# A decoder step with experts: PE's loops split by kind of expert, half of the token gather moved into the first expert's second quarter, router weights as the stationary side, norms by chunk

## The chip, the core and the metric

The kernel runs on one core of a Trainium2 chip. Its engines are TensorE (PE, with its weight loads shown apart as PEld), VectorE (DVE), ScalarE (ACT), GpSimd (POOL) and SyncE (SP, which here only issues DMAs). The metric is the time of one execution in device microseconds (us).

## The reference

Two layers for a prompt of 256 tokens and a sample group of 8 x 4 tokens, 288 in all, of width 1024. Layer 0 (attention, RWKV and a dense SwiGLU) is not touched but for its second norm. Layer 1 is a pooling mixer and a mixture of eight experts of which each token uses two:

```python
def modulate(x, g, shift, scale):
    return rms_norm(x, g) * (1 + scale) + shift

def moe_ffn(h, router_w, router_b, wg, wu, wd):
    logits = jnp.einsum('btd,de->bte', h, router_w).astype(f32) + router_b
    top_v, top_i = lax.top_k(logits, TOP_K)
    gates = jax.nn.softmax(top_v, axis=-1)
    combine = jnp.einsum('btk,btke->bte', gates, jax.nn.one_hot(top_i, N_EXPERTS))
    y = jnp.zeros(h.shape, f32)
    for e in range(N_EXPERTS):
        y = y + combine[..., e:e + 1] * swiglu(h, wg[e], wu[e], wd[e])
    return y
```

Each expert has an inner width of 3584; its three float32 matrices are 44 MB, so the eight are 352 MB.

## The kernel before

Activations lie transposed, eight chunks of 128 features by 288 tokens (`xT`, `hT`). There are four norms, numbered 0 to 3. Each ends in a root on ACT (`inverse_root`, L1857: Ln, then Exp). In `mean_of` (L2214) DVE then multiplies all of `xT` by it in one instruction (L2220), and `modulated` (L2225) applies gain and shift: two instructions for the samples (L2228, L2229), then one for each chunk of the prompt (L2232). Every instruction of L2232 raises `h_ready`, on which PE waits chunk by chunk.

Norm 2 stands ahead of the pooling mixer. While DVE and POOL work on it, PE makes the last six pieces of the conditioning (`ada` and `fold`): for each piece eight products into a bank, ACT's copy of the bank (L1838), eight small products from that copy. PE's program has the mixer's products (`pool0` to `pool7`) and the mean square of norm 3 behind these pieces.

After norm 3 comes the router. PE holds a chunk of 128 tokens as the stationary side and streams the eight columns of the router's weights past it (`route`, 24 products), then transposes `hT` back to rows of tokens (24 transposes, L1806), then ranks the tokens (`rank`), makes the gate rows and transposes `xT` (L1827). DVE finds the top two, numbers the tokens (`moe_number`, L985) and writes the plan of work (`moe_plan`, L999). The gather (`moe_gather`, L621) is a product with a 0/1 matrix. It sorts the tokens by expert into `xall`, in two halves of 288 places, each of 24 products into eight banks which ACT and DVE copy out. DVE's order is: plan, the second half's 0/1 matrices, the first half's copies. PE begins with the experts when both halves are out (`moe_tensor`, L930).

The experts run as items of a loop that every engine has in its program. An item's word in the plan says whether it has a heavy expert (up to 144 or up to 176 tokens, two bodies of code, `heavy_round`, L685), a light one (at most 64 tokens, `light_round`, L636) or both. An item goes in four rounds, one for each quarter of the inner width, heavy before light. In this input item 0 is light alone, items 1 to 3 are a heavy and a light expert each (item 1 of the wider body, 2 and 3 of the narrower), item 4 is light alone; the others are empty. After an item's rounds `heavy_rows` (L725) transposes the heavy sums.

PE's code of this loop stands in this order: head of the item (reads the plan's word), head of the round with three waits, wide heavy body, narrow heavy body, light body, end of the round, the two forms of `heavy_rows`, end of the item. So a round jumps over the bodies that it doesn't run.

SP loads the weights of a round as six DMAs (`moe_round`, L903: gate, up and down, each in a part of 4 and one of 3 columns of 128) into a ring that holds one round. It issues each one when PE has used the same place in the round before. Item 0's round 0 is loaded during the router.

## Time and profile before

| | |
|---|---|
| time, median of 3 runs | 1818.53 us (1818.48 to 1818.73) |
| the profiled execution's own time | 1820.28 us |
| its span | 1818.40 us, mean granted clock 0.956 |
| PE busy / DVE / ACT / POOL | 1672.1 / 357.4 / 229.9 / 91.4 us |
| moved by DMA | 480.19 MB, 264 GB/s over the span |
| gather (first half) begins | 739.84 us |
| first round of item 0 begins on PE | 775.91 us |
| item 1, 2, 3, 4 begin on PE | 879.93, 1176.23, 1430.19, 1685.86 us |

The span goes from the first to the last instruction; the times of the runs lie within 0.2 us of it, that of the profiled execution 1.9 us above it. Busy time alone doesn't say what bounds a stage: PE is busy nearly all the time from 950 us on, while in item 0 and item 4 it waits for weights.

### The profile page before, as it was taken

How to read it: one execution, taken by the hardware profiler on the slowest of the kernel's cores; microseconds unless marked ns; L12 is line 12 of the kernel's file. 1: busy time of each engine (PE TensorE's matmuls, PEld its weight loads, DVE VectorE, ACT ScalarE, POOL GpSimd, SP SyncE). 2: the span in 40 equal slices, each digit the busy share in tenths (PEclk: the TensorE clock that was granted, in tenths of full speed). 3: DMA queues.
4: the chain of work that ended last, by engine and by line, in shares of the span. 5: the costliest groups of instructions: out<-in, count | busy, mean ns of one | idle time of the engine just before them, and what ended most of it. 6: DMA issues, size and time to landing. Idle time of an engine off the chain costs nothing.

```text
span 1818.4 us, 28152 instructions
## 1 busy us (share of the span) xinstructions
PE 1672.1 (92%) x11184; PEld 1229.0 (68%) x11185; DVE 357.4 (20%) x752; ACT 229.9 (13%) x458; POOL 91.4 (5%) x142
## 2 busy tenths in 40 slices
PE   5999899889999998887999999999999999999873
PEld 3677676667777765632769788688779778876321
DVE  2225753520111137600000000100000000001002
ACT  2114333210000012200100000100000100000001
POOL 5000420100000004000000000000000000000001
PEclk8999899799999998898999999999999999999987
DMA  9762234742653467079968879899999989999994
GB/s 337 260 239 93 86 94 98 244 153 93 231 185 139 162 231 255 2 274 387 393 241 328 325 266 336 317 316 386 349 340 368 345 317 342 384 349 339 394 387 178
DMA packets 234962, 480.19 MB, mean 264 GB/s; under 512 B 16319, under 2 KB 90435, under 8 KB 234755
## 3 DMA queue, kind: packets, MB, share of 16 engines
q1 hardware_dynamic: 229259, 470.47, 72.0%
q0 software_dynamic: 4080, 5.44, 1.0%
q10 hardware_dynamic: 1552, 3.28, 0.5%
q8 instruction: 52, 0.85, 0.2%
q14 instruction: 19, 0.16, 0.0%
HBM read 472.13 MB, written 7.38 MB: 264 GB/s over the span
## 4 chain that ended last, share of the span: by engine, by line
PE 80%; DMA 6%; DVE 5%; SPq 4%; issue 2%; ACT 1%; ACTq 0%; DVEq 0%
PE bank L1128 79%; DMA ring<-in_moe_w_up 5%; SPq L2821 1%; SPq L2828 1%; SPq L2803 1%; SPq L2813 1%; DMA ring<-in_w_in 1%; DVE wide L2220 0%; DVE wide L2645 0%; DMA ring<-in_state_rwkv 0%; PE bank L734 0%; PE bank L1322 0%; DVE wide L2236 0%; DVE ring L2503 0%; ACT other L767 0%
## 5 line engine op out<-in xcount | busy, mean ns | idle before, releaser
L1128 PE MATMUL bank<-wide,ring 128*128 128x144 f32 (+4 forms) x4560 | 688.1, 318 | 16.8 <-issue 7.1
L1128 PEld LDWEIGHTS bank<-wide,ring 128*128 128x128 f32 (+2 forms) x4560 | 609.4, 184 | 100.5 <-issue 31.5
L1128 PE MATMUL bank<-ring 128*64 128x512 f32 (+4 forms) x1824 | 296.3, 480 | 40.1 <-DMA ring<-in_moe_w_up 26.8
L1128 PE MATMUL bank<-other,ring 128*128 128x144 f32 (+3 forms) x1760 | 269.4, 321 | 0.0
L1128 PEld LDWEIGHTS bank<-other,ring 128*128 128x128 f32 (+1 forms) x1760 | 245.6, 187 | 23.2 <-issue 4.2
L1128 PEld LDWEIGHTS bank<-ring 128*64 128x64 f32 (+2 forms) x1824 | 120.5, 150 | 196.5 <-issue 187.7
L1128 PE MATMUL bank<-ring,other 128*64 128x512 f32 x560 | 128.0, 596 | 8.4 <-ACT other L767 8.4
L840 DVE TENSOR_TENSOR other<-other,bank 64x512 f32<-64x512 f32 (+1 forms) x40 | 24.5, 612 | 441.9 <-ACT other L764 441.9
L1128 PEld LDWEIGHTS bank<-ring,other 128*64 128x64 f32 x560 | 38.4, 137 | 75.4 <-issue 64.3
L858 DVE TENSOR_TENSOR other<-other,bank 128x288 f32<-128x288 f32 (+3 forms) x48 | 20.9, 436 | 339.2 <-PE bank L1128 313.1
L1128 PEld LDWEIGHTS bank<-const,other 64*128 64x128 f32 (+3 forms) x624 | 54.9, 166 | 36.6 <-issue 30.3
L764 ACT ACTIVATE other<-bank 64x512 f32<-64x512 f32 (+1 forms) x40 | 21.6, 540 | 394.5 <-PE bank L1128 382.6
L1128 PE MATMUL bank<-const,other 64*128 64x64 f32 (+4 forms) x624 | 62.4, 264 | 0.9 <-DVE other L840 0.6
L777 ACT ACTIVATE other<-bank 128x288 f32<-128x288 f32 (+3 forms) x48 | 18.9, 396 | 350.1 <-PE bank L1128 331.5
L1838 ACT ACTIVATE other<-bank 128x512 f32<-128x512 f32 (+6 forms) x71 | 35.5, 527 | 154.1 <-PE bank L1128 128.3
L1128 PE MATMUL bank<-ring,silucT 128*32 128x512 f32 x384 | 48.9, 637 | 5.7 <-DMA ring<-in_ada_w 5.7
L2782 POOL TENSOR_TENSOR small<-const 128x1 f32<-128x1 f32 x1 | 0.2, 192 | 1061.5 <-DMA expert_rows<-ring 1061.5
L2598 DVE TENSOR_TENSOR other<-other,bank 128x288 f32<-128x288 f32 x22 | 10.0, 454 | 163.5 <-PE bank L1128 163.5
L2119 ACT ACTIVATE other<-bank 128x288 f32<-128x288 f32 x22 | 9.0, 410 | 214.6 <-PE bank L1128 214.6
L767 ACT ACTIVATE other<-bank 128x256 f32<-128x256 f32 (+1 forms) x40 | 14.3, 357 | 157.1 <-PE bank L1128 157.1
L1128 PE MATMUL bank<-other 128*128 128x288 f32 (+3 forms) x128 | 31.9, 426 | 2.2 <-DVE wide L1095 1.1
L1128 PE MATMUL bank<-wide,const 128*128 128x288 f32 (+1 forms) x82 | 26.3, 461 | 6.4 <-DVE wide L2236 2.4
(364 smaller groups left out, 848.2 us busy)
## 6 DMA issues: line engine op xcount, KB each, us to landing
ring<-in_moe_w_gate SPq DMA_DIRECT2D x32, 2048.0 KB, 8.4
ring<-in_moe_w_up SPq DMA_DIRECT2D x32, 2048.0 KB, 12.8
ring<-in_moe_w_down SPq DMA_DIRECT2D x32, 2048.0 KB, 16.7
ring<-in_ada_w SPq DMA_DIRECT2D x24, 2048.0 KB, 10.5
ring<-in_moe_w_gate SPq DMA_DIRECT2D x32, 1536.0 KB, 11.1
ring<-in_moe_w_up SPq DMA_DIRECT2D x32, 1536.0 KB, 14.8
ring<-in_moe_w_down SPq DMA_DIRECT2D x32, 1536.0 KB, 16.5
ring<-in_w_in SPq DMA_DIRECT2D x5, 2048.0 KB, 9.1
```

Of the source, the lines that this page charges most:

```text
L764: act.activation(sg[0:HALF, part, 0:P * n], B[part][HALF:P, 0:P * n], ACT.Silu).then_inc(s("moe_silu"), 2)
L767: act.activation(eaT_few[:, j0:j0 + n, :], B[TURN + part][:, 0:n * HALF].rearrange("p (j q) -> p j q", j=n), ACT.Copy).then_inc(s("moe_sil ...
L777: act.activation(sg[:, p % 2, 0:w], B[2 * (p % 2)][:, 0:w], ACT.Silu).then_inc(s("moe_silu"), 3 if p == 3 else 1)
L840: dve.tensor_tensor(ea[0:HALF, part, 0:P * n], sg[0:HALF, part, 0:P * n], B[part][0:HALF, 0:P * n], ALU.mult)\
L858: dve.tensor_tensor(eaT[:, 2 * p:2 * p + n, 0:k], sg[:, p % 2, 0:n * k].rearrange("p (c q) -> p c q", c=n), B[2 * (p % 2) + 1][:, 0:n * k] ...
L1128: return pe.matmul(out, lhsT, rhs, start=start, stop=stop, skip_group_check=True)
L1838: me.give(act.activation(out, in_, ACT.Copy), sem)
L2598: do(TT(ffact[:, i % 2, n % 4, :], ffsilu[:, n % 2, :], banks[f"up{n}"][:, 0:N], ALU.mult), s("act_ready"))
L2803: sp.dma_start(dst, src).then_inc(s(f"slot{place_of(g)}"), 16)
L2813: sp.dma_start(dst, src).then_inc(s("small_loaded"), 16)
L2821: return sp.value_load(pages[0:1, NPG * q + j:NPG * q + j + 1], min_val=0, max_val=a["cache_fox_k"].shape[1] - 1)
L2828: sp.dma_start(dst, src).then_inc(s(sem), 16)
```

## The change

Four things are changed.

1. **Norms 1 to 3 by chunk.** The multiplication of all of `xT` by the root is gone. The samples' gain comes ahead of the root; after it come two short instructions for the samples and then, for each chunk, one instruction on DVE with gain and root together (`h_scaled`) and one on ACT that adds the shift (`shifted`, raises `h_ready`). Norm 0 stays.
2. **The router.** The weights, padded with zeros to 32 columns, are the stationary side and all 288 tokens stream past, chunk c into the group of 32 partitions c mod 4 of one bank. DVE copies the four partial sums out (`router_part`), three products with the constant `fold` add them up and turn them to rows of tokens. Of the transposes (`rows_of_h`) one stands between, three behind, and two behind the ranking.
3. **The second half of the gather** (`gather_rest`) stands in the second round of item 0, chunk by chunk through banks 0 to 3, behind the wait for the end of the first round. Its 0/1 matrices and `moe_rows` are made by DVE after the first half's copies and the clearing of the sums' banks.
4. **PE's loops.** The question of the kind is asked once for each item, and each kind has its own loop of rounds: light alone, wide heavy with light, narrow heavy with light. The second half of the gather stands in each of the three, behind a test of the round's number.

```diff
         def moe_gather(pe, mm):
             B = banks.tiles
-            for part in range(2):
+            for blk, (_, w) in enumerate(BLK):
+                pe.wait_ge(s("hot_ready"), blk + 1)
+                for c in range(DC):
+                    last = mm(B[c][:, 0:N], htok[0:w, blk, P * c:P * (c + 1)], hot[0:w, 0, blk, :], blk == 0, blk == 2)
+                    if blk == 2:
+                        last.then_inc(s("gather_mm"), 1)
+                    elif blk == 0 and c < 4:
+                        last.then_inc(s(("moe_down", "moe_turn", "moe_gate", "moe_up")[c]), 2)
+
+        def gather_rest(pe, mm):
+
+            B = banks.tiles
+            pe.wait_ge(*after("moe_act", 5))
+            pe.wait_ge(s("hot_ready"), 6)
+            for c in range(DC):
+                if c >= 4:
+                    pe.wait_ge(s("all_dve" if c % 2 else "all_act"), 4 + (c - 4) // 2 + 1)
                 for blk, (_, w) in enumerate(BLK):
-                    pe.wait_ge(s("hot_ready"), 3 * part + blk + 1)
-                    for c in range(DC):
-                        if part and blk == 0:
-                            pe.wait_ge(s("all_dve" if c % 2 else "all_act"), c // 2 + 1)
-                        last = mm(B[c][:, 0:N], htok[0:w, blk, P * c:P * (c + 1)], hot[0:w, part, blk, :], blk == 0, blk == 2)
-                        if blk == 2:
-                            last.then_inc(s("gather_mm"), 1)
-                        elif part == 0 and blk == 0 and c < 4:
-                            last.then_inc(s(("moe_down", "moe_turn", "moe_gate", "moe_up")[c]), 2)
+                    last = mm(B[c % 4][:, 0:N], htok[0:w, blk, P * c:P * (c + 1)], hot[0:w, 1, blk, :], blk == 0, blk == 2)
+                last.then_inc(s("gather_mm"), 1)
+            for sem in ("all_act", "all_dve"):
+                pe.wait_ge(s(sem), DC)
...
                     with act.Fori(0, ROUNDS) as r:
                         first = act.snap(ROUNDS * x + r, min_val=0, max_val=ROUNDS * ITEMS)
                         R = act.snap(first + r * both, min_val=0, max_val=ROUNDS * ITEMS)
+                        quarter = act.snap(ROUNDS * i + r, min_val=0, max_val=ROUNDS * ITEMS)
+                        with act.If(quarter == 1):
+                            for dst, src in gathered(act, 1, 0):
+                                act.activation(dst, src, ACT.Copy).then_inc(s("all_act"), 1)
+                            act.wait_ge(s("all_act"), DC)
+                            act.wait_ge(s("all_dve"), DC)
...
             with pe.Fori(0, ITEMS) as i:
                 held, many, light, both, x, heavy = slot_of_plan(pe, i)
-                with pe.If(held + light > 0):
+                def heavy_item(k):
                     with pe.Fori(0, ROUNDS) as r:
                         first = pe.snap(ROUNDS * x + r, min_val=0, max_val=ROUNDS * ITEMS)
-                        pe.wait_ge(s("xe_ready"), 2 * i + 2)
-                        pe.wait_ge(*after("out_act", 3 * heavy))
-                        pe.wait_ge(*after("out_dve", 3 * heavy))
                         turn = pe.snap(first + r * both, min_val=0, max_val=ROUNDS * ITEMS)
-                        with pe.If(held > 0):
-                            by_kind(pe, many, lambda k: heavy_round(pe, mm, turn, k, heavy))
+                        quarter = pe.snap(ROUNDS * i + r, min_val=0, max_val=ROUNDS * ITEMS)
+                        with pe.If(quarter == 1):
+                            gather_rest(pe, mm)
+                        heavy_round(pe, mm, turn, k, heavy)
                         with pe.If(light > 0):
                             light_round(pe, mm, turn + both)
-                    with pe.If(held > 0):
-                        by_kind(pe, many, lambda k: heavy_rows(pe, k, heavy, ROUNDS * x + ROUNDS + ROUNDS * both))
+                    heavy_rows(pe, k, heavy, ROUNDS * x + ROUNDS + ROUNDS * both)
+
+                with pe.If(held + light > 0):
+                    pe.wait_ge(s("xe_ready"), 2 * i + 2)
+                    pe.wait_ge(*after("out_act", 3 * heavy))
+                    pe.wait_ge(*after("out_dve", 3 * heavy))
+                    with pe.If(held < 1):
+                        with pe.Fori(0, ROUNDS) as r:
+                            turn = pe.snap(ROUNDS * x + r, min_val=0, max_val=ROUNDS * ITEMS)
+                            quarter = pe.snap(ROUNDS * i + r, min_val=0, max_val=ROUNDS * ITEMS)
+                            with pe.If(quarter == 1):
+                                gather_rest(pe, mm)
+                            light_round(pe, mm, turn)
+                    with pe.Else():
+                        by_kind(pe, many, heavy_item)
...
             for c in range(odd, DC, 2):
                 engine.wait_ge(s("gather_mm"), DC * part + c + 1)
-                yield xall[:, c, N * part:N * (part + 1)], banks.tiles[c][:, 0:N]
+                yield xall[:, c, N * part:N * (part + 1)], banks.tiles[c % 4 if part else c][:, 0:N]
...
             moe_plan(dve, do)
-            do(dve.tensor_scalar(slot_hi, slot_at, -float(N), None, ALU.add))
-            moe_hot(dve, do, 1)
-            for part in range(2):
-                for dst, src in gathered(dve, part, 1):
-                    dve.tensor_copy(dst, src).then_inc(s("all_dve"), 1)
-                if part == 0:
-                    moe_rows(dve, do)
-            dve.wait_ge(s("all_act"), DC)
-            dve.wait_ge(s("all_dve"), DC)
+            for dst, src in gathered(dve, 0, 1):
+                dve.tensor_copy(dst, src).then_inc(s("all_dve"), 1)
+            dve.wait_ge(s("all_act"), DC // 2)
+            dve.wait_ge(s("all_dve"), DC // 2)
             for i in range(4):
                 m = dve.memset(banks.tiles[ACC + i][:, :], 0.0)
             m.then_inc(s("acc_zero"), 1)
+            do(dve.tensor_scalar(slot_hi, slot_at, -float(N), None, ALU.add))
+            moe_hot(dve, do, 1)
+            moe_rows(dve, do)
             vector_items(dve)
...
-            b = banks.open(pe, "route", (s("logits"), 3))
-            for blk, (t0, w) in enumerate(BLK):
-                for c in range(DC):
-                    if blk == 0:
-                        pe.wait_ge(s("h_ready"), 3 * DC + c + 1)
-                    last = mm(b[0:w, NE * blk:NE * (blk + 1)], hT[:, c, t0:t0 + w], routerw[:, c, :], c == 0, c == DC - 1)
...
+            b = banks.open(pe, "route", once("part_copied"))
+            for c in range(DC):
+                pe.wait_ge(s("h_ready"), 3 * DC + c + 1)
+                last = mm(b[32 * (c % 4):32 * (c % 4) + 32, 0:N], routerw[:, c, :], hT[:, c, :], c < 4, c >= 4)
             last.then_inc(once.give("route_mm"), 1)
-            for n in range(6):
+
+            def rows_of_h(n):
                 t0, w = BLK[n // 2]
                 b = banks.open(pe, f"ht{n}", (s("htok_ready"), n + 1))
                 for c in range(4):
                     last = pe.transpose(b[0:w, P * c:P * (c + 1)], hT[:, 4 * (n % 2) + c, t0:t0 + w], ident)
                 last.then_inc(s("ht_mm"), 1)
+
+            rows_of_h(0)
+            pe.wait_ge(*once("part_copied"))
+            b = banks.open(pe, "logit", (s("logits"), 3))
+            for blk, (t0, w) in enumerate(BLK):
+                last = mm(b[0:w, NE * blk:NE * (blk + 1)], router_part[:, t0:t0 + w], K("fold")[:, 0:NE], True, True)
+            last.then_inc(once.give("logit_mm"), 1)
+            for n in range(1, 4):
+                rows_of_h(n)
...
             last.then_inc(once.give("rank_mm"), 1)
+            rows_of_h(4)
+            rows_of_h(5)
...
+            def shifted(i):
+
+                shift = modT[i // 2][:, 24 * (i % 2):24 * (i % 2) + 8, :]
+                for c in range(DC):
+                    act.wait_ge(s("h_scaled"), DC * (i - 1) + c + 1)
+                    v = hT[:, c, 0:NP]
+                    me.give(act.activation(v, v, ACT.Identity, bias=shift[:, c, 0:1]), s("h_ready"))
...
             root(2)
+            shifted(2)
             for half in range(2):
                 act.wait_ge(s("pb_mm"), half + 1)
...
+                if i:
+                    hs = by_seq(hT[:, :, NP:N])
+                    do(TT(hs, by_seq(xT[:, :, NP:N]), spread(gainT[i][:, :, 1:9], 3, NT), ALU.mult))
                 dve.wait_ge(s("rooted"), i + 1)
-                do(TT(hT[:, :, :], xT[:, :, :], spread(rstd[:, :], 1, DC), ALU.mult))
+                if i == 0:
+                    do(TT(hT[:, :, :], xT[:, :, :], spread(rstd[:, :], 1, DC), ALU.mult))
...
-                do(TT(hs, hs, spread(gainT[i][:, :, 1:9], 3, NT), ALU.mult))
+                if i:
+                    do(TT(hT[:, :, NP:N], hT[:, :, NP:N], spread(rstd[:, NP:N], 1, DC), ALU.mult))
+                else:
+                    do(TT(hs, hs, spread(gainT[i][:, :, 1:9], 3, NT), ALU.mult))
                 do(TT(hs, hs, spread(mod(i, 0)[:, :, 1:9], 3, NT), ALU.add))
                 for c in range(DC):
                     v = hT[:, c, 0:NP]
+                    if i:
+                        me.give(STT(v, xT[:, c, 0:NP], gainT[i][:, c, 0:1], rstd[:, 0:NP], ALU.mult, ALU.mult), s("h_scaled"))
+                        continue
                     me.give(TS(v, v, gainT[i][:, c, 0:1], mod(i, 0)[:, c, 0:1], ALU.mult, ALU.add), s("h_ready"))
...
             dve.wait_ge(*once("route_mm"))
+            do(dve.tensor_copy(router_part, banks["route"][:, 0:N]), once.give("part_copied"))
+            dve.wait_ge(*once("logit_mm"))
             for blk, (_, w) in enumerate(BLK):
-                me.give(TT(logit[0:w, blk, :], banks["route"][0:w, NE * blk:NE * (blk + 1)], routerb[0:w, :], ALU.add), s("logits"))
+                me.give(TT(logit[0:w, blk, :], banks["logit"][0:w, NE * blk:NE * (blk + 1)], routerb[0:w, :], ALU.add), s("logits"))
```

The "..." also stand for DVE's like test of the round's number, for ACT's part of the first gather, for the two other calls of `shifted`, and for the clearing of the router's padded weights by POOL at the start, on which SP waits once. In the diff, `gathered`'s second half takes its banks as c mod 4.

How it moves instructions. First PE, from the mean square of norm 3 to the experts, before:

```order
L1128 MATMUL bank<-const,modT 128x128 x8
L1128 MATMUL bank<-routerw,wide 128x8 x16
L1128 MATMUL bank<-routerw,wide 32x8 x8
L1806 MATMUL bank<-const,wide 128x128 x16
L1806 MATMUL bank<-const,wide 32x128 x8
L1128 MATMUL bank<-low,const 128x8 x3
L1128 MATMUL bank<-low,const 32x8 x3
L1128 MATMUL bank<-low,const 128x8 x3
L1128 MATMUL bank<-const,silucT 32x128 x8
L1827 MATMUL bank<-const,wide 128x128 x16
L1827 MATMUL bank<-const,wide 32x128 x8
L1128 MATMUL bank<-other 128x288 x48
```

and in the changed kernel (the `low,const` rows are the ranking, `other` is the gather):

```order
L1156 MATMUL bank<-wide,routerw 32x288 x8
L1833 MATMUL bank<-const,wide 128x128 x4
L1156 MATMUL bank<-const,wide 128x8 x2
L1156 MATMUL bank<-const,wide 32x8
L1833 MATMUL bank<-const,wide 128x128 x12
L1156 MATMUL bank<-low,const 128x8 x3
L1156 MATMUL bank<-low,const 32x8 x3
L1156 MATMUL bank<-low,const 128x8 x3
L1833 MATMUL bank<-const,wide 32x128 x8
L1156 MATMUL bank<-const,silucT 32x128 x8
L1865 MATMUL bank<-const,wide 128x128 x16
L1156 MATMUL bank<-other 128x288 x24
```

Eight wide products and three narrow ones stand for the 24, eight transposes moved behind the ranking, and 24 of the gather's 48 products are gone from here. Second ACT, at the root of norm 2, before:

```order
L1859 ACTIVATE rstd<-rstd 128x288
L1860 ACT_TABLE_LOAD
L1860 ACTIVATE rstd<-rstd 128x288
L2128 ACTIVATE other<-bank 128x32x15 x2
L1838 ACTIVATE other<-bank 128x512 x4
```

and now:

```order
L1897 ACTIVATE rstd<-rstd 128x288
L1898 ACT_TABLE_LOAD
L1898 ACTIVATE rstd<-rstd 128x288
L1910 ACTIVATE wide<-wide,modT 128x256 x8
L2176 ACTIVATE other<-bank 128x32x15 x2
L1876 ACTIVATE other<-bank 128x512 x4
```

The eight shifts moved in ahead of the copies of the pooling state and of the four `ada` copies for which PE waits. Third PE in the loop of items, from the gather to the first round, before:

```order
L1128 MATMUL bank<-other 128x288 x48
L937 UNCONDITIONAL_BRANCH
L937 ISA
L740 TENSOR_LOAD ring
L740 ISA x2
L940 REGISTER_ALU x4
L940 COMPARE_AND_BRANCH
L941 UNCONDITIONAL_BRANCH
L941 ISA
L944 REGISTER_ALU x2
L944 ISA
L947 COMPARE_AND_BRANCH
```

where the last branch goes over both heavy bodies (168 products each) to the light one; and now, from the item's test of the kind on:

```order
L978 COMPARE_AND_BRANCH
L979 UNCONDITIONAL_BRANCH
L979 ISA
L982 COMPARE_AND_BRANCH
L1156 MATMUL bank<-other 128x288 x24
L982 UNCONDITIONAL_BRANCH
L684 REGISTER_ALU x2
L684 ISA
L685 ISA
L1156 MATMUL bank<-ring 64x512 x16
L1156 MATMUL bank<-ring 64x384 x12
```

The light body follows the item's head at once, with the second half of the gather between, and the two heavy loops, each with a light body of its own, stand behind it. The loop of items now has 599 products (three gathers of 24, three light bodies of 53, two heavy ones of 168 and two `heavy_rows` of 16 transposes); before it had 421.

## Rows read from the trace of the kernel before

**Rows 1.** The page: chain that ended last, by engine; DMA queue of the program's code.

```profile
PE 80%; DMA 6%; DVE 5%; SPq 4%; issue 2%; ACT 1%; ACTq 0%; DVEq 0%
...
q8 instruction: 52, 0.85, 0.2%
```

**Rows 2.** Chain in order of time, norm 1 (start us, us, what).

```profile
391.86 2.57 DVE wide L2220
...
395.94 4.18 PE bank L1128 x8
```

**Rows 3.** Timeline (start, us, engine, line, operation, [idle before]): DVE and ACT on one chunk.

```profile
663.78 4.13 DVE L2236 SCALAR_TENSOR_TENSOR wide<-wide,modT 128x256 f32<-128x256 f32 x8
...
715.55 0.40 ACT L2147 ACTIVATE silucT<-modT 128x256 f32<-128x256 f32 x1
```

**Rows 4.** Timeline, norm 2 to the mean of norm 3.

```profile
681.40 2.56 DVE L2220 TENSOR_TENSOR wide<-wide,rstd 128x2304 f32<-128x2304 f32 x1 [2.33 <-ACT rstd L1860]
...
682.10 0.60 ACT L1838 ACTIVATE other<-bank 128x512 f32<-128x512 f32 x1
...
682.84 1.93 PE L1128 MATMUL bank<-const,other 128*128 128x9 f32 x16
...
696.42 2.19 PE L1128 MATMUL bank<-wide,other 128*128 128x288 f32 x8
...
712.96 0.46 DVE L2216 TENSOR_SCALAR rstd<-bank 128x288 f32<-128x288 f32 x1 [1.27 <-PE bank L1128]
```

**Rows 5.** Timeline, norm 3 to the ranking and the gather's inputs.

```profile
715.75 2.56 DVE L2220 TENSOR_TENSOR wide<-wide,rstd 128x2304 f32<-128x2304 f32 x1 [1.42 <-ACT rstd L1860]
...
719.82 7.92 PE L1128 MATMUL bank<-routerw,wide 128*128 128x8 f32 x48 [3.88 <-DVE wide L2232]
...
727.67 4.73 PE L1806 MATMUL bank<-const,wide 128*128 128x128 f32 x24
...
732.24 1.96 PE L1128 MATMUL bank<-low,const 128*128 128x8 f32 x18
...
736.11 3.63 ACT L1838 ACTIVATE other<-bank 32x512 f32<-32x512 f32 x7 [0.29 <-PE bank L1128]
```

**Rows 6.** Timeline: products of four groups of 32 columns, 512 wide.

```profile
562.05 1.92 PE L1128 MATMUL bank<-ring,silucT 128*32 128x512 f32 x16
```

**Rows 7.** Stretches: us, busy PE, PEld, DVE, ACT, POOL, granted clock, DMA share, GB/s.

```profile
720.00:728.00 8.00, 8.00 (x50) 7.95 (x51) 2.09 (x8) 0.00 (x0) 0.00 (x0) 0.50 0.02 8
...
769.00:776.00 7.00, 0.09 (x2) 0.12 (x4) 1.87 (x4) 0.00 (x0) 0.00 (x0) 0.51 0.03 7
```

**Rows 8.** Timeline: the gather's two halves, and the first round of item 0.

```profile
739.84 13.35 PE L1128 MATMUL bank<-other 128*128 128x288 f32 x50 [1.00 <-issue]
...
754.34 13.85 PE L1128 MATMUL bank<-other 128*128 128x288 f32 x46 [1.15 <-DVE wide L1095]
...
775.91 12.66 PE L1128 MATMUL bank<-ring 128*64 128x512 f32 x56 [7.72 <-issue]
```

**Rows 9.** Timeline, item 0: SP's first issue, PE's second round.

```profile
784.76 0.37 SPq L921 DMA_DIRECT2D ring<-in_moe_w_gate  x1
...
798.33 7.04 PE L1128 MATMUL bank<-ring 128*64 128x512 f32 x32
```

**Rows 10.** Chain in order of time, item 0's waits for weights, and the borders of items.

```profile
805.84 20.32 DMA ring<-in_moe_w_up
...
835.96 18.44 DMA ring<-in_moe_w_up
...
878.33 1.60 issue
...
930.31 3.48 issue
...
954.85 70.73 PE bank L1128 x442
...
1174.83 1.41 issue
```

37 lines of the change are left out of this document (21 added, 16 removed).

## The prediction

> **What bounds the kernel now.** Read the chain of work first: PE carries 80% of it, DVE 5%, waits for weights 6% [rows 1]. So a step counts when it stands between two pieces of PE's work, and the places are the short stretches in which PE isn't the one that is waited for. In order of time these are norm 1, from the root to the first product [rows 2]; norm 2, where PE works through the conditioning while DVE makes the mixer's inputs [rows 4]; norm 3, router, ranking and gather [rows 5, 8]; item 0, whose third and fourth rounds wait some 20 us each for weights [rows 10]; then the items with a heavy expert, where PE runs without a gap (442 records in 70.73 us); and the borders between items. There, look at "issue", time in which PE waited for nothing that the profile shows.
>
> **Norm 1: -2.1.** Before, the first product starts 4.1 us after the root [rows 2]. Now two short DVE instructions (0.9), one chunk on DVE (4.13 / 8 = 0.52) and one on ACT (0.40 and a handover of 0.1) [rows 3] come first: about 2.0. Chunks then come each 0.52 us; a product of 288 columns takes as long (two records of 2.19 / 8 [rows 4]), so the stream hides them. Nothing on ACT waits behind. Bounds 0 and -2.8.
>
> **Norm 2: +4.5.** DVE's chain gets shorter by half a microsecond, but ACT's program now has the eight shifts ahead of the `ada` copies. The first copy ran at 682.10 [rows 4]. Now ACT follows DVE through 681.4 + 0.9 + 8 x 0.52 + 0.5 = 687.0, copies the pooling state (1.0) and comes to `ada` at 688.0, 5.9 us late. PE's small products at 682.84 wait for that copy, and everything behind them is in order on PE: the remaining pieces and then the mixer's products, which began at 696.42 as soon as the last piece was done. They begin at 702.3 at best; four times 2.19 brings 711.0; the mean square's eight products behind them, no longer spread between DVE's residuals, take 4.4 (0.55 each). That is 715.4 against 712.96: +2.4. A PE that has idled 5.9 us also comes back at the lower of its clock levels: of 769 to 776, an idle stretch, the granted clock was 0.51 [rows 7]. About 4.5 us more for the work that then runs at half speed is the other end, by estimate: +6.9. If the cover held after all, -0.6. I take the middle of the two likely ends, 4.5.
>
> **Router to gather: -2.4.** The last chunk is ready at 715.75 + 0.9 + 4.1 + 0.5 = 721.3; that was no later before, since the router's products began at 719.82 and went on for 7.92 [rows 5], bound by their weight loads (PEld 7.95 of 8.00 us [rows 7]). They become eight of 288 columns in four groups; 16 records of 512 columns in such groups took 1.92 [rows 6], so after the last chunk about 1.0 is left even at the clock of 0.50 that stood there [rows 7]. Then a copy of 288 columns (0.5) and three narrow products (0.9) are new: the logits come at about 723.7 instead of 727.7. DVE's top two follow; PE has 16 transposes instead of 24 ahead of the ranking (4.73 / 24 = 0.2 each), which so starts near 727 instead of 732.24. But the eight transposes that moved behind it, the gate rows, the 24 transposes of `xT` and ACT's copies of them (until 739.74 [rows 5]) still stand ahead of the gather, and PE does more of them at the lower clock. Of the 5 us I keep 2.4; bounds 0 and -5.
>
> **Gather to the first round: -20.0.** From the gather's start to round 0 were 36.1 us (739.84 to 775.91 [rows 8]). Now the first half stays, 48 records at 13.35 / 50 = 12.8, with DVE's last copy 0.5 (the plan is done by then; DVE no longer makes the second half's matrices first). The second half, 13.85 with the wait ahead of it, is gone. The entry to round 0 was 7.72: in it a copy of 0.5, about 2.8 for the plan's word, tests and waits (1.4 to 1.6 of it is seen at other borders [rows 10], the rest is my estimate), and 4.4 that I read as the fetch of the light body's code, since the branch goes over 336 products; in 769 to 776 DMA moved 7 GB/s, some 49 KB, when no data was due [rows 7]. Now that body follows at once: 12.8 + 0.5 + 2.8 = 16.1.
>
> **The second half in round 1: +7.1.** PE's round 0 takes 22.4 us (775.91 to 798.33). Then it waits 1.0 for DVE's sum, makes the 24 products (12.8) and waits 1.0 for the copies, so round 1 starts 37.2 after round 0, uses its first weights for 7.0 [rows 9], and only then are round 2's issued, at 44.2. Round 1's own weights have landed by about 40, so the queue runs dry. From a dry queue the first weights of the next round but one landed 41.4 later (784.76 to 826.16 [rows 9, 10]): round 3 can start at 85.6, before at 78.5 (854.40). A third of the gain goes back here.
>
> **Heavy to light: -3.5.** In item 1's first round PE lost 3.48 us between the heavy and the light body, with all data there [rows 10]; now the light body follows without a branch.
>
> So far: -2.1 + 4.5 - 2.4 - 20.0 + 7.1 - 3.5 = -16.4.
>
> **The borders: +29.** Code is fetched in pieces: 52 in this execution, 16.4 KB each [rows 1]. The 3.48 is the telling row. The light body had run in four rounds until 877, and at 930, after 168 other products, its code had to be fetched again. Only when a loop's pieces have all come in order does it run without this (954.85: heavy and light in one, and 1.41 at the border at 1174.83 [rows 10]). The loop of items had 421 products then; it has 599 now. PE goes at each border to the end of the loop, behind both heavy bodies, back to the head, on to the kind's body, and over the 24 products of the gather. Each place that isn't at hand costs 3.5 (930) to 4.4 us (768), and PE is the bound there, so nothing hides it. I count one at the border of items 0 and 1 (1.5 hidden by ACT's taking of tokens): 2.9; two at the next (end and head): 8.8; three at the next (head, body, the piece behind the test): 13.2; one at the last, partly hidden by the wait for weights that follows: 3.0; and 1.5 for the lower clock after such pauses. Sum 29.4. Bounds 0 (all stays at hand) and four at each heavy border.
>
> The Trainium skill (Runtime: NRT & Kernel Launch, Instruction fetch mechanics) states that PE holds 2048 instructions in blocks of 256 and that a taken branch out of what is held stops for a fetch. With four instructions to a product (two to a transpose), the loop before fits by that figure and the loop after doesn't. By that rule, the trace agrees: pieces of 16.4 KB, and no pause in later items before. If more were held than it says, the sum would be the first rival's.
>
> **The sum.** -16.4 + 29.4 = +13.0. Against the span of 1818.4 that is 1831.4; the profiled execution itself took 1820.3 and would take 1833; the runs' median stands at 1818.5, so 1831.5.
>
> **Rivals.**
> - *The loop stays at hand* (chance 0.18). Each piece of code, once fetched, is kept, so the borders cost the first visit alone, 2.9: -16.4 + 2.9 = -13.5, so 1805. For it: rounds follow each other without a gap, 442 records in one [rows 10]. Against it: the 3.48. The point from which the change loses is the fourth fetch in all (16.4 / 4.4 = 3.7).
> - *One fetch at each border* (0.10): -16.4 + 2.9 + 4.4 + 4.4 = -4.7, so 1814.
> - *Norm 2's wait is covered and the borders cost half* (0.07), if ACT's shifts end before PE needs the copies: -16.4 - 5.1 + 14.7 = -6.8, so 1812. Covered with full borders it is 1826, inside the forecast.
> - *Four at each heavy border* (0.08): -16.4 + 2.9 + 17.6 + 17.6 + 4.4 = +26, so 1845.
>
> **How the numbers follow.** The forecast, slower by the borders, has the rest, 0.57, with 1822 to 1838 as its own range. A measurement of this kernel can tell 0.2%, 3.6 us, from no change. Faster: all of the first rival, two thirds of the second and more than half of the third, 0.29. Slower: the last rival and nine tenths of the forecast, 0.59. The same: what is left, 0.12. The range reaches to the first rival's time and nearly to the last one's, and leaves out a tenth at each end: 1804 to 1843.
>
> **What would show it.** Round 0 of item 0 starts near 756 (+-4) with an idle of about 3 us instead of 7.72; the mixer's products start after 702; round 3 of item 0 starts near 841; no pause between heavy and light in item 1; and between items 1 and 2, and 2 and 3, the chain shows 8 us and more of "issue" where 1.41 stood. If these borders still read 1.4, the forecast is wrong and the first rival holds. If round 0 starts no earlier than 765, the router part is wrong.

## The result, and the profile after

The changed kernel takes 1856.59 us (median of 4 runs, 1854.65 to 1857.84) against 1818.63 for the kernel before (4 runs, 1818.48 to 1819.54): 1.0207 times as long, 95% interval 1.0189 to 1.0224. The prediction was 1831.5 with a range of 1804 to 1843. The direction was right, the time lies 25 us above the forecast and 14 above the range. The profiled execution took 1857.79 us, its span is 1855.9.

The table follows the lead of the changed kernel over the kernel before through the program, from the start times that the chains of work of both show. Negative is earlier. The middle column adds up the prediction's terms to the same place.

| place | before | after | lead predicted | lead measured |
|---|---|---|---|---|
| round 0 of item 0 | 775.91 | 755.26 | -20.0 | -20.7 |
| round 3 of item 0 | 854.53 | 845.38 | -12.9 | -9.2 |
| item 1 | 879.93 | 876.86 | -10.0 | -3.1 |
| item 1, second round | 954.85 | 947.34 | -13.5 | -7.5 |
| item 2 | 1176.23 | 1186.16 | -4.7 | +9.9 |
| item 3 | 1430.19 | 1459.74 | +8.5 | +29.6 |
| item 4 | 1685.86 | 1724.95 | +11.5 | +39.1 |
| end of the span | 1818.40 | 1855.9 | +13.0 | +37.5 |

So up to round 0 the sum held to within a microsecond (its terms are gone through one by one below). A few microseconds went wrong in item 0, and the rest at the four borders of items.

The chain of work of the changed kernel, in order of time (start us, us, what). First norms 2 and 3, router and gather, which answer [rows 4, 5, 8]:

```profile
679.43 2.79 ACT wide L1910 x7
...
683.63 0.49 ACT other L1876
...
714.23 0.47 DVE rstd L2265
...
719.11 3.37 PE bank L1156 x16
...
738.35 12.09 PE bank L1156 x48
...
753.39 1.87 issue
755.26 19.13 PE bank L1156 x94
```

ACT's shifts (L1910) stand ahead of its copy for the conditioning (683.63), the router's products take 3.37 us instead of 7.92, and PE stands idle for 4.85 us between the gather's first half and round 0 (750.4 to 755.3), the last 1.87 of them issue on the chain, where it stood idle for 7.72 before. Then item 0 and the borders, from the same chain (they answer [rows 8 and 10]):

```profile
778.51 14.84 PE bank L1156 x48
...
845.38 20.15 PE bank L1156 x94
...
870.00 6.86 issue
876.86 70.07 PE bank L1156 x430
```

```profile
1167.13 19.03 issue
...
1441.21 18.53 issue
...
1714.55 10.40 issue
```

778.51 is the second half of the gather. The 430 records at 876.86 are a heavy and a light body in one stretch, without the 3.48 us that stood between them before. The four rows of issue are the borders: 6.86, 19.03, 18.53 and 10.40 us where the kernel before had 1.60, 1.41, 1.41 and 1.46. That is 48.9 us more, and the prediction had 27.9 for them and 1.5 for the clock. The queue of the program's code, from the page of the changed kernel, against 52 pieces in [rows 1]:

```profile
q8 instruction: 68, 1.11, 0.3%
```

And from the view of DMA queues, four single microseconds of the pause from 1167.13 to 1186.16: 1168 to 1169, 1174 to 1175, 1181 to 1182 and 1185 to 1186 us (packets, MB, share of the engines). In the other microseconds of the pause no code moved:

```profile
q8 instruction: 1, 0.02, 7.1%
...
q8 instruction: 2, 0.03, 22.5%
...
q8 instruction: 1, 0.02, 6.2%
...
q8 instruction: 2, 0.03, 20.4%
```

Six pieces of code come in this one pause, and they come in four goes, not at once. In half microseconds the goes begin at 1168.0, 1174.0, 1181.5 and 1185.0, so there are gaps of 6.0, 7.5 and 3.5 us between them. The last gap is the short one, and by then the weights' queue had run out (139 GB/s and less from 1182 on, 360 and more before). The pause from 1441 has four goes as well, at 1442.5, 1448.0, 1454.0 and 1459.0. The kernel before fetched nothing at this border (1170 to 1178 us).

### The profile page after: what moved, and what is told of

The parts are those of the page before. It is cut to its first block, busy times and chain, and to the rows that moved or that the text cites. A ratio compares the mean times of both kernels' runs of the same rounds, so it can differ in the third digit from the quotient of the medians.

```text
span 1855.9 us, 27999 instructions
## 1 busy us (share of the span) xinstructions
PE 1672.8 (90%) x11158; PEld 1224.6 (66%) x11159; DVE 354.5 (19%) x753; ACT 239.9 (13%) x482; POOL 89.8 (5%) x143
## 4 chain that ended last, share of the span: by engine, by line
PE 83%; DMA 5%; issue 4%; DVE 3%; SPq 3%; ACT 2%; ACTq 1%; DVEq 0%
PE bank L1156 81%; DMA ring<-in_moe_w_up 3%; DMA ring<-in_ada_w 1%; SPq L2884 1%; SPq L2891 1%; SPq L2865 0%; DMA ring<-in_state_rwkv 0%; PE bank L746 0%; PE bank L1350 0%; ACT other L779 0%; ACT L1898 0%; DVE ring L2562 0%; SPq L2915 0%; ACTq L752 0%; ACT wide L1910 0%
## 5 line engine op out<-in xcount | busy, mean ns | idle before, releaser
L1156 PE MATMUL bank<-ring,silucT 128*32 128x512 f32 x384 | 53.1, 685 | 5.8 <-DMA ring<-in_ada_w 5.8
L1156 PEld LDWEIGHTS bank<-ring,silucT 128*32 128x32 f32 x384 | 11.4, 119 | 30.0 <-issue 23.8
## 6 DMA issues: line engine op xcount, KB each, us to landing
ring<-in_moe_w_up SPq DMA_DIRECT2D x32, 2048.0 KB, 12.8
```

What stands on the lines that cost most here:

```text
L1156: return pe.matmul(out, lhsT, rhs, start=start, stop=stop, skip_group_check=True)
```

## The experiments

In all runs the time of the kernel before, measured beside them, was 1818.1 to 1818.7 us. Lengths of code are counted from the program: four instructions for a product (two matmuls and two weight loads; the 24 products of the gather's first half left 48 records on PE), two for a transpose (24 left 24 records), one for the rest. A piece is counted as 256 instructions, 16.4 KB [rows 1]. "Dead products" are products behind a test that is never true.

### What makes the borders slow: four runs

**One loop**: the change without its fourth part.

```diff
-                def heavy_item(k):
...
-                    with pe.If(held < 1):
-                        with pe.Fori(0, ROUNDS) as r:
...
+                    with pe.Fori(0, ROUNDS) as r:
...
+                        with pe.If(quarter == 1):
+                            gather_rest(pe, mm)
+                        with pe.If(held > 0):
+                            by_kind(pe, many, lambda k: heavy_round(pe, mm, turn, k, heavy))
                         with pe.If(light > 0):
                             light_round(pe, mm, turn + both)
```

> The changed kernel with PE's loops put back as they were: one loop of rounds with both heavy bodies and the light body once each, the gather's second half once, behind its test. PE's loop is 1,816 instructions by count (four for a product, two for a transpose) instead of 2,461; before it was 1,715. Theory (the borders of the changed kernel pay for code that has to be fetched again): the four borders go back to about 1.5 us each, which takes away 5.3 + 17.6 + 17.1 + 8.9 us and 3.1 us of slower work behind them, and the fetch between heavy and light in item 1 comes back (+3.5 to +4.4): 1856.6 - 52 + 4 = 1808.6, up to 1815 if one more fetch falls on a border, since the loop starts at another place of a 16.4 KB piece. Rival (the pause is made by what stands at the borders: the test of the quarter, the waits of the gather's second half): these are still there, 1845 to 1857, with 15 us and more of issue at the borders of items 1, 2 and 3.

Measured 1963.49 us, 1.0801 (1.0783 to 1.0819): neither. The chain shows no slow border at items 1 and 2, but from item 2 on a pause in every round:

```profile
1239.62 17.18 issue
1256.80 61.12 PE bank L1147 x430
...
1321.90 17.42 issue
```

The code queue on its page:

```profile
q8 instruction: 118, 1.93, 0.4%
```

118 pieces of code instead of 68, though this loop is shorter by 645 instructions than the changed kernel's. In the 82 us from 1236 to 1318, one round, nine pieces came, and the whole loop is 7.1 pieces long. So the cause of the theory was right, fetches of code, but "the loop is too long" can't be all of it.

**Loops by kind alone**, in the kernel before (the same lines the other way round, without `gather_rest`).

> The kernel before with loops by kind alone: gather, router and norms as before, no second half in the loop. PE's loop is 2,158 instructions by count. Theory of the prediction (over 2,048 instructions the loop doesn't fit, and each border pays as in the changed kernel): 1818.6 + 52 - 4 = 1866. Theory of pieces (PE holds eight pieces of 256 instructions and always fetches the piece behind the running one; which piece is lost depends on the order of visits): one fetch on the path at each of the borders 0 to 1, 1 to 2 and 2 to 3, at about 6 us under a full weight queue, and 4 us less between heavy and light: 1818.6 + 18 - 4 = 1832. Rival (loops by kind cost nothing by themselves): 1814. The Trainium skill (Runtime: NRT & Kernel Launch, Instruction fetch mechanics) states 2048 instructions in blocks of 256 for PE.

Measured 1846.77 us, 1.0160 (1.0143 to 1.0177), 64 pieces: between the 1832 and the 1866 of the two theories, and on neither. Its borders in the chain:

```profile
873.17 6.23 issue
...
1170.20 7.72 issue
...
1432.11 17.96 issue
...
1704.71 6.78 issue
```

By the length of the pauses that is one fetch at three borders and three at one, where the theory of pieces had one at three and none at the last. The loops by kind cost 28 us with nothing else changed, and the borders slow down without any test of the quarter and without the gather's waits. The rival that put it on these falls.

**Dead code in the loop of before**: products behind a test that is never true, at the end of the loop of items.

```diff
                     with pe.If(held > 0):
                         by_kind(pe, many, lambda k: heavy_rows(pe, k, heavy, ROUNDS * x + ROUNDS + ROUNDS * both))
+                with pe.If(heavy > 14):
+                    for c in range(60):
+                        mm(banks.tiles[c % 4][:, 0:P], ident, ident, True, True)
```

> The kernel before, with 60 products that are never run (behind a test that is never true) at the end of the loop of items: 1,959 instructions, from 40.01 to 47.66 in pieces of 256, so on eight pieces, and the piece behind the last one is the ninth. Nothing else differs. By size alone (under 2,048 instructions it fits): 1818.6 to 1820, borders of 1.4 us. Theory of pieces (the piece behind the running one takes a place as well, so the head of the loop is lost): nothing until the border of items 1 and 2, then two or three fetches on the path at 2 to 3 (12 to 18 us) and one at 3 to 4 (6): 1836 to 1843, and some 14 pieces more than the 52 of before.

> The kernel before, with 178 products that are never run at the end of the loop of items: 2,431 instructions, nearly the length of the changed kernel's loop (2,461), with none of its changes. If the length of the loop's code makes the borders slow: three fetches on the path at 1 to 2 and at 2 to 3, one or two at 0 to 1 and at 3 to 4, so 1818.6 + 6 + 17.5 + 17.5 + 9 = 1868. If the pauses come from the loops by kind, the tests of the quarter or the gather's waits, none of which is here: 1818.6 to 1820.

With 60: 1839.12 us, 1.0117 (1.0100 to 1.0134), 66 pieces. With 178: 1862.85 us, 1.0248 (1.0231 to 1.0265), 70 pieces. The slowest borders in their chains, with 60 (2 to 3, 3 to 4), then with 178 (1 to 2, 2 to 3, 3 to 4):

```profile
1427.37 15.13 issue
...
1697.31 9.17 issue
```

```profile
1177.92 7.99 issue
...
1440.66 19.85 issue
...
1716.52 15.19 issue
```

Code that never runs makes the borders of the kernel before nearly as slow, in sum, as the change does: 44 us with about the length of the changed kernel's loop. Which border pays differs: 1 to 2 took 7.99 us here, against the three fetches that were expected and the 19.03 of the changed kernel. And 60 products that keep the loop under 2,048 instructions already cost 20, where size alone said nothing.

### Does the place count? The dead code ahead of the loop

Three runs of the kernel before with its loop untouched and 50, 56 or 64 dead products ahead of it.

```diff
             pe.wait_ge(*once("planned"))
+            word = pe.value_load(plan[0:1, 0:1], min_val=0, max_val=4095)
+            with pe.If(word > 4000):
+                for c in range(56):
+                    mm(banks.tiles[c % 4][:, 0:P], ident, ident, True, True)
```

> The kernel before, its loop untouched (1,715 instructions), with 56 products that are never run ahead of the loop, behind a test. So the loop's code only lies at another place: from 40.91 to 47.61 in pieces of 256 instructions instead of from 40.01 to 46.71. By size nothing changes: 1818.6 to 1821. Theory of pieces with the place counted in (eight pieces are held, the one behind the running piece is always brought in, and a piece counts as entered some 30 instructions before its end, as the run with one loop needs it): head, bodies and end of a round now stand on nine pieces where they stood on eight, so each round of items 2 and 3 fetches them all again, as in the run with one loop, where eight pauses of 17.2 to 18.1 us stood: 1818.6 + 8 x 17.4 - 3 = 1955, within 1935 to 1970, and some 118 + 10 pieces instead of 52.

> The same with 64 products that are never run: eight more than in the run with 56, and the loop moved by just over one whole piece, from 41.03 to 47.73. Theory of pieces with the place: as the kernel before, 1818.6 to 1820, with 53 pieces, borders of 1.4 us. If dead code ahead of the loop cost by itself, or the more the more it is: above the run with 56.

> As the runs with 56 and 64 products that are never run ahead of the loop of the kernel before, now with 50. Theory of pieces, mended: with the program taken to lie 34 instructions further than counted until now and no reading ahead, one rule gives the number of pieces of eight of the nine kernels so far to within one (52, 68, 118, 64, 66, 53, 53, 53; the ninth, with 178 dead products at the loop's end, comes out four too high). By it, 50 is the one place between 48 and 64 where a round of items 2 and 3 (its head, narrow body, light body, end) stands on nine pieces: 1818.6 + 8 x 17.4 - 3 = 1955 (1935 to 1970), 118 to 121 pieces. If the place doesn't matter, as the run with 56 seemed to say: 1818 to 1823, 53 pieces.

With 56: 1822.05 us (1.0019, 1.0010 to 1.0029), 53 pieces. With 64: 1819.89 us (1.0010, 1.0000 to 1.0021), 53 pieces. With 50: 1849.32 us (1.0171, 1.0149 to 1.0193), 68 pieces. The runs with 56 and with 50 missed their expectations, the first wholly, the second in size: not every round fetches again, but 15 more pieces come than with 56. Two borders are slow that take 1.4 in the kernel before and the other two, and one pause stands within item 3 (1506.33), where those have none. From its chain:

```profile
1429.52 11.50 issue
...
1506.33 5.32 issue
...
1704.73 11.56 issue
```

So the place counts by itself: the same loop, the same instructions run, 24 instructions of code that never runs more or fewer, and 27 us between the two. The expectations from here on use a "mended rule" of eight pieces, with one number set from these runs, by how much the program lies further on than counted. It gives the number of pieces to within one for eight of the first nine programs (the changed kernel's 68 and the run with one loop's 118 among them) and four too many for the run with 178 dead products. Beforehand it was right for two of the later programs (49 and 53) and said one piece fewer than the changed kernel's for a third, which fetched the same 68; for the run with 50 it was wrong (118 to 121 instead of 68). Its working is not shown here, so it is a guess: that the place counts is shown, where the limits lie is open.

The Trainium skill (Runtime: NRT & Kernel Launch, Instruction fetch mechanics) gives PE 2048 instructions in blocks of 256, which makes the eight pieces; it also says that prefetch is purely sequential and that only a window of two pages escapes a fetch after a jump. With that the trace doesn't agree. From 1170 to 1690 us the kernel before ran items 2 and 3, eight rounds with jumps over whole bodies, and its code queue moved this:

```profile
q8 instruction: 4, 0.07, 0.0%
```

### What one fetch costs

**Quiet**: the changed kernel, its weights of items 1 to 4 loaded only in their first chunk.

```diff
-                sp.dma_start(moe_tile(kind, part), src).then_inc(loaded(kind, part), 16)
+                dst = moe_tile(kind, part)
+                if not isinstance(R, int):
+                    dst, src = dst[:, 0:1, :], src[:, 0:1, :]
+                sp.dma_start(dst, src).then_inc(loaded(kind, part), 16)
```

> The changed kernel with the code of PE untouched; the weights of items 1 to 4 are loaded only in their first chunk of 128 rows (an eighth of gate and up, a quarter or a third of down), so the rest of the products work on old weights. What the borders cost when the weight queue isn't full: if a fetch of code takes longer behind weights (6 us between dependent fetches there, against 3.5 to 4.4 us in the stretches of the kernel before that the prediction read), the borders of items 1 and 2, and 2 and 3, fall from 19.0 and 18.5 us of issue to 10.5 to 13; if the price doesn't hang on the queue and only the number of fetches was counted too low, they stay at 17 to 19. The time as a whole isn't comparable, since the waits for weights are gone too.

The same 68 pieces; in its chain the borders of items 1 and 2, and 2 and 3:

```profile
1165.45 14.30 issue
...
1434.27 12.14 issue
```

14.30 and 12.14 instead of 19.03 and 18.53 (one execution): the theory holds for the larger part, though the first border stays above the 13 expected. The goes can be followed one by one in the view of DMA queues, in half microseconds. Here they begin at 1165.0, 1170.0, 1175.0 and 1178.5, and at 1433.5, 1436.5, 1441.0 and 1445.5: gaps of 4.5 and 4.0 us on average, and the first go of each comes ahead of the pause. In the changed kernel the gaps are 5.7 and 5.5 on average. The pauses say the same: less the 1.41 that a border takes anyway, and divided by the three gaps, 4.3 and 3.6 us here, near the prices of the prediction (3.5 to 4.4), and 5.9 and 5.7 behind the weights. Whether the first go, which comes some 1 us into the pause of the changed kernel, is to be counted as a fetch on the path is not shown. If it is, four fetches at 4.4 us make the same 17.6. That the price depends on the queue doesn't hang on this: the same number of goes took 4.7 and 6.4 us less without the weights.

### Norm 2 and the gather's second half

**Norm 2 as before**, in the changed kernel.

```diff
             root(2)
-            shifted(2)
...
-                if i:
+                if i % 2:
                     hs = by_seq(hT[:, :, NP:N])
...
-                if i == 0:
+                if i % 2 == 0:
                     do(TT(hT[:, :, :], xT[:, :, :], spread(rstd[:, :], 1, DC), ALU.mult))
```

> The changed kernel with norm 2 as in the kernel before (DVE multiplies all of xT by the root, then gain and shift in one instruction on DVE; ACT's eight shifts gone); norms 1 and 3 stay by chunk. Theory (ACT's shifts delay the copy that the conditioning's small products wait for): the first copy comes 6 us earlier, the mean square of norm 3 is read near 709.5 instead of 714.23, and the time falls by 4.7: 1856.6 - 4.7 = 1852 (1850.5 to 1853.5). Rival (a wait behind it, for POOL's or DVE's inputs of the mixer, takes the place): 1856 to 1857.

Measured 1847.55 us (1846.06 to 1850.67), so 9.0 less than the changed kernel and below the expected range. The mean squares of norms 2 and 3 in its chain:

```profile
672.69 0.47 DVE rstd L2264
...
707.06 0.47 DVE rstd L2264
```

From one to the other are 34.4 us; in the changed kernel 39.0 (675.19 to 714.23), before 34.4. That is 4.7 us, as predicted (4.5). PE's timeline of the changed kernel shows where they come from:

```profile
684.26 3.55 PE L1156 MATMUL bank<-const,other 128*128 128x9 f32 x16 [4.78 <-ACT other L1876]
```

PE stands idle for 4.78 us until ACT's copy is there, and then works at a granted clock of 0.50 from 684 to 692 us, where the kernel before had 1.00. These small products take 3.55 us instead of 1.93 [rows 4] and the `ada` products behind them 6.41 instead of 3.64, so the lower clock alone costs 4.4. Part of both is won back behind them, where the mixer's products and the mean square run without gaps.

Another 1.5 goes between norm 3 and the gather, which starts at 729.71 (22.65 after it, against 738.35 - 714.23 = 24.12). In the profiles another 2.5 us stand ahead of norm 2, where the two programs don't differ: in six profiles of programs alike up to there the mean square of norm 2 is read between 672.3 and 675.2. So norm 2's edit costs some 6 us, a loss.

**Eight products** in place of 24 in the second half.

```diff
-                for blk, (_, w) in enumerate(BLK):
-                    last = mm(B[c % 4][:, 0:N], htok[0:w, blk, P * c:P * (c + 1)], hot[0:w, 1, blk, :], blk == 0, blk == 2)
-                last.then_inc(s("gather_mm"), 1)
+                mm(B[c % 4][:, 0:N], htok[:, 0, P * c:P * (c + 1)], hot[:, 1, 0, :], True, True).then_inc(s("gather_mm"), 1)
```

> The changed kernel with 8 instead of 24 products in the gather's second half: for the last 288 places only the first 128 tokens are gathered, the other 160 are left out. What the second half costs in item 0: from round 0 to round 3 PE took 78.6 us before and takes 90.1 now. Theory (PE's wait for weights, 12.2 us in three waits before and 7.1 in two now, hides only the part of the second half that fits into one round's wait, some 5 us): 8 products are 5 us and the two waits around them 2.3, so 7.3 - 5 = 2 to 4 are left: 81 to 83. Rival (the queue runs dry whenever the order of a round is interrupted, whatever the length): 88 to 90. The time as a whole isn't comparable: PE's loop is 64 instructions shorter in each of its three copies and lies otherwise on its pieces.

Round 0 began at 753.21 and round 3 at 831.52 (one execution): 78.3 us, the 78.6 of before, and less than the 81 to 83 expected. Eight products (4.16 us) are hidden wholly. The view of waits says how much room there was. PE's waits for weights in item 0, before (775 to 880 us) and after (755 to 876 us): total, number, longest:

```profile
PE bank L1128 <- DMA ring<-in_moe_w_up: 12.2, 3, 5.7
```

```profile
PE bank L1156 <- DMA ring<-in_moe_w_up: 7.1, 2, 5.8
```

A round had at most 5.7 us of idle time to give in the kernel before. The rows of 20 us in the chain [rows 10] are the transfer's own time; during most of it PE was still at work on the round before. The second half with the waits around it is some 17 us (14.84, and 0.9 and 1.4 for DVE's sum and copy); 12.2 - 7.1 = 5.1 of it went into PE's idle time, which leaves 12. From round 0 to round 3 it is 11.5.

### A better place, and a better kernel

**One loop, placed**: the run with one loop, with 32 dead products ahead of it; and the changed kernel with 36.

> The run with one loop, with 32 products that are never run ahead of the loop and nothing else changed: 1,816 instructions, moved by 0.65 of a piece. By the mended rule 53 pieces instead of 118: no fetches in the rounds of items 2 and 3, one on the path in all (about 6 us, at item 2). The changed kernel without what its borders cost (-52), with the fetch between heavy and light back (+3.5) and that one: 1856.6 - 52 + 3.5 + 6 = 1814 (1807 to 1819). If the 17 us at each round come from the one loop with the second half in it and not from its place: 1963.

> The changed kernel with 36 products that are never run ahead of its loop, so that it starts near the start of a piece, where the one loop would be cheapest. By the mended rule the loops by kind (2,461 instructions, ten pieces) fetch 28 to 32 pieces again wherever they lie, here 28 against 29: borders of 12 to 19 us stay, 1850 to 1860. If place alone decides, as between the two runs with one loop: borders of 2 us and some 1805 to 1812.

One loop, placed: 1833.69 us (1824.87 to 1836.28; 1.0073, 1.0053 to 1.0092), 53 pieces. So 32 products that never run take 130 us off the run with one loop. It missed its expectation by 20 us, and the chain shows where:

```profile
750.53 6.31 issue
...
929.07 3.29 issue
...
933.89 3.38 issue
...
1177.36 9.28 issue
```

There are two fetches between heavy and light where one was reckoned, the light body's fetch is back ahead of round 0, and at item 2 it is 9.28 instead of 7.4; PE comes back at a lower clock (0.65 from 929 to 942 us, 0.88 from 1187 to 1209, 1.00 ahead of each). The changed kernel with 36: 1853.73 us (1.0198, 1.0183 to 1.0213), 68 pieces, its borders at items 2 and 3:

```profile
1164.88 19.00 issue
...
1438.99 21.40 issue
```

So no good place was found for the loops by kind, in the two that were tried; they are 9.6 pieces long. One loop can be placed well or badly.

**Put together.** Norms 1 and 3 and the router as changed; norm 2 and the loop of rounds as before; the second half at item 0's third round; one form of `heavy_rows`; and five of the light body's seven turning products as transposes (the edit leaves the first of each part as it was; the expectation says six). That makes 1,761 instructions. In front stand 36 dead products, and in the second run 30.

```diff
-                    m = mm(B[TURN + part][:, HALF * j:HALF * (j + 1)], ea[0:HALF, part, P * j:P * (j + 1)],
-                           ident[0:HALF, 0:HALF], True, True)
+                    turned, rows = B[TURN + part][:, HALF * j:HALF * (j + 1)], ea[0:HALF, part, P * j:P * (j + 1)]
+                    if j:
+                        m = pe.transpose(turned, rows, ident[0:HALF, 0:HALF])
+                    else:
+                        mm(turned, rows, ident[0:HALF, 0:HALF], True, True)
...
-                        by_kind(pe, many, lambda k: heavy_rows(pe, k, heavy, ROUNDS * x + ROUNDS + ROUNDS * both))
+                        heavy_rows(pe, CAP, heavy, ROUNDS * x + ROUNDS + ROUNDS * both)
```

> A kernel put together by what the runs showed: the change without its loops by kind (one loop of rounds as before), the second half of the gather at the head of item 0's third round, where PE waits for weights anyway, norm 2 as before, one form of heavy_rows for both heavy bodies, six of the light body's seven small products that turn rows as transposes (fewer instructions), and 36 products that are never run ahead of the loop so that it lies from 40.02 to 46.90. Theory of pieces with the place: borders of 1.4 us, one fetch of 6 at most; from the kernel before -3.4 (norm 1), -2.8 (router), -19.2 + 4.4 (the gather's second half gone, but the light body's code is fetched again ahead of round 0): 1818.6 - 21 = 1797.6, up to 1806. If the second half in the third round costs its 14.8 us after all: 1812. If the place doesn't matter and one loop with the second half in it is slow whatever its place: 1940 to 1960, as the run with one loop.

> The kernel put together from the runs, with 30 instead of 36 products that are never run ahead of its loop, and nothing else changed; its loop then keeps to eight pieces by the mended rule (49 pieces in all by it, where the run with 36 had 53). The three pauses that the run with 36 showed beyond those of the kernel before should go: 9.28 ahead of round 0 to some 7.7, 8.73 between heavy and light to some 3.5, 9.22 at the border of items 1 and 2 to 1.4, so 1811.7 - 14.6 = 1797 (1793 to 1802). If place isn't the cause: 1811.

With 36: 1811.66 us (1807.43 to 1815.17; 0.9960, 0.9948 to 0.9972), 53 pieces. With 30: 1795.00 us (1793.34 to 1795.50; 0.9870, 0.9855 to 0.9885), 49 pieces, faster than both kernels. The run with 36 missed its 1797.6 (up to 1806); the run with 30 came out as expected. Pauses in their chains, with 36, then with 30:

```profile
745.23 9.28 issue
...
916.35 8.73 issue
...
1162.47 9.22 issue
```

```profile
746.13 6.28 issue
...
913.89 3.44 issue
...
1155.39 1.84 issue
```

Six products that never run make these three pauses 15.7 us shorter, and the time is 16.7 us shorter. (A further 1.64 us of issue stands at 920.60 with 30, behind the second of them.)

So the 1812 of "if the second half costs its 14.8 us after all" had the time of the run with 36 for another reason. In the run with 30, PE's waits for weights in item 0 (752 to 862 us) are down to 3.4 us, from 12.2 before:

```profile
PE bank L1154 <- DMA ring<-in_moe_w_up: 3.4, 4, 1.3
```

From round 0 to the next border's issue item 0 takes 107.4 us (752.41 to 859.79), against 102.4 in the kernel before and 114.7 in the changed kernel. So in the third round the second half costs far less than in the second, though the transposes shorten these rounds too. They do so in every round, which no expectation counted:

```profile
937.82 64.36 PE bank L1154 x406
...
1008.15 64.36 PE bank L1154 x406
```

A round of item 1 takes 70.33 us here and 71.14 in the kernel before (954.85 to 1025.98, then to 1097.12), and one of items 2 and 3 61.38 instead of 62.18. The transposes are the only edit to the work of these rounds. Over twelve heavy rounds that is some 9 us, by estimate, of what the put-together kernel gains, and it has nothing to do with the place of the code.

All kernels that do the whole work, by the length of PE's loop:

| kernel | loop, instructions | dead products | pieces fetched | us |
|---|---|---|---|---|
| before | 1,715 | none | 52 | 1818.6 |
| before | 1,715 | 64 ahead | 53 | 1819.9 |
| before | 1,715 | 56 ahead | 53 | 1822.1 |
| before | 1,715 | 50 ahead | 68 | 1849.3 |
| put together | 1,761 | 30 ahead | 49 | 1795.0 |
| put together | 1,761 | 36 ahead | 53 | 1811.7 |
| one loop, placed | 1,816 | 32 ahead | 53 | 1833.7 |
| one loop | 1,816 | none | 118 | 1963.5 |
| before | 1,959 | 60 within | 66 | 1839.1 |
| loops by kind alone | 2,158 | none | 64 | 1846.8 |
| before | 2,431 | 178 within | 70 | 1862.9 |
| changed | 2,461 | 36 ahead | 68 | 1853.7 |
| changed, norm 2 as before | 2,461 | none | 68 | 1847.6 |
| changed | 2,461 | none | 68 | 1856.6 |

## Why the prediction was right in direction and wrong in size

- **Norm 1, -2.1: right.** The root ends at 391.00, the first product starts at 393.19; that is 2.2 us where 4.2 lay before (391.77 to 395.94).
- **Norm 2, +4.5: right in mechanism and to the mean of norm 3** (4.7 by two chains); with what follows it costs some 6. That it is this edit is shown by undoing it. That "the middle of the two likely ends" met the number is partly luck: the lower clock came in full, 4.4 us as in the upper end of 6.9, while the delay ahead of it was smaller (4.8 us of idle instead of 5.9), and so were the products behind it (12.1 us instead of 13.2).
- **Router to gather, -2.4: right.** From the mean of norm 3 to the gather 24.1 us instead of 26.9, so -2.8.
- **Gather to round 0, -20.0: right, -19.2.** It took 16.9 instead of 36.1; the working had 16.1. That the 7.72 of [rows 8] held a fetch of the light body's code is borne out: PE's idle time ahead of round 0 is 4.85 when the body follows at once, and 9.25 when the jump is put back (the run put together with 30), 4.4 more.
- **The second half in round 1, +7.1: mis-sized, +11.5.** The step that failed is that round 0's weights and their queue set the next rounds "from a dry queue", a sum over transfers. The view of waits would have come nearer: PE waits 5.7 us at most in a round, and 5.1 of the 17 were hidden. Reading the 20 us of the DMA row in [rows 10] as PE's wait was the error of the first part as well ("wait some 20 us each"). The working also took 12.8 us for the 24 products, which ran 14.84.
- **Heavy to light, -3.5: right, -4.4** (item 1's first round 70.5 instead of 74.9 us).
- **The borders, +29: the mechanism right, the size wrong; this is the term that failed.** Measured, against predicted: 5.3 (2.9), 17.6 (8.8), 17.1 (13.2), 8.9 (3.0), and about 3 of slower work behind them instead of 1.5: 52 instead of 29.4. Two mistakes lie in it. The number: the prediction counted two fetches at the first heavy border and three at the second; the code came in four goes at both, with three gaps between them, and at the last border in two goes (1715.5 and 1721.5) that the wait for weights did not hide. The price: 3.5 and 4.4 us came from rows at 930 and 768 us [rows 7, 10], a change of body within an item and a stretch without traffic. Behind the weights of items 1 to 4 a gap takes 5.5 to 5.7 on average, and 4.0 to 4.5 with the weights cut down. How the 17.6 of a border divides between number and price hangs on whether the first go counts, and stays open. The price of a DMA was taken from a quieter stretch than the one it was used in.
- **The rivals.** "The loop stays at hand" is refuted. "Four at each heavy border" had the size (17.6 each) and the four goes, though its even price of 4.4 is not what the gaps show (6.0, 7.5 and 3.5 at the first); its total was 12 us short for the first and last borders and for item 0.
- **The reason given, length against 2,048 instructions, was half of it.** The changed kernel's 2,461 instructions were fetched again at both places tried. But 1,959 instructions, short enough by that figure, cost 20 us, and the one loop of 1,816 takes 1963 or 1834 us by its place. That the borders of the kernel before were free was partly luck of place: with 50 dead products ahead the same loop is 31 us slower.

Sum of the misses: 52 - 29.4 = 23 at the borders and 11.5 - 7.1 = 4 in item 0, less some 2 gained elsewhere, give the 25 between 1831.5 and 1856.6.

## What to carry to other kernels

Look at the code queue and at "issue" on the chain as at any other resource: when a loop of the bounding engine grows, count its code in pieces of 16.4 KB, try it at more than one place, and price a fetch in the stretch where it will happen. Splitting a loop to save a jump of 3.5 us was a loss here, 28 us by itself, since the copies no longer stayed at hand. And read what an engine can hide from its own waits, not from the length of the transfer that the chain shows.

## What the runs showed of the hardware that was not expected

- PE's time hangs on where its loop lies in the program: 50, 56 or 64 products that never run, ahead of an unchanged loop, gave 1849.3, 1822.1 and 1819.9 us; 32 of them took 130 us off the run with one loop.
- One and the same loop of 1,816 instructions was fetched again in every round of items 2 and 3 at one place (nine pieces and a pause of some 17.2 us for a round of 65 us of work), and not at all in these rounds with 32 dead products ahead of it.
- A fetch of code takes longer beside weights: from one go to the next 4.0 to 4.5 us on average with the weights cut down, 5.5 to 5.7 beside them, and the goes came one after the other.
- After such a pause PE comes back slower. Behind the pause at 1167 the changed kernel's PE, busy throughout, was granted a clock of 0.50 until 1190 us, the lower of its two levels, 1.2 of 2.4 GHz, and 1.00 from 1192 on; the kernel before had 1.00 at this border. 1188 to 1190 us (us, PE busy, granted clock, DMA share, GB/s):

```profile
1188.00:1190.00 2.00, 2.00 (x10) 0.50 0.00 0
```
